# Two state loads moved behind the weight pieces, and weight casts issued in smaller steps, in a hybrid RWKV-7 and mLSTM layer

### What does this kernel compute?

```python
ada_shift, ada_scale, ada_gate = jnp.split(jax.nn.silu(c) @ w_ada + b_ada, 3, axis=-1)
h = rmsnorm(x, g_norm) * (1.0 + ada_scale[:, None]) + ada_shift[:, None]
p = h @ w_in
p_shift, z_a, qk_pre, v_b, o_b, i_b, f_b, z_b, gl_a, gl_b = split_cols(p, IN_SIZES)
prev = jnp.concatenate([shift0[:, None].astype(p.dtype), p_shift[:, :-1]], axis=1)
ps = p_shift + mu_shift * (prev - p_shift)
r, k, v, wl, al = split_cols(ps, SHIFT_SIZES)
y_a, S_T = rwkv7_mix(r, k, v, wl, al, S0, ...)
out_a = (y_a * jax.nn.silu(z_a.astype(f32))).astype(x.dtype)
buf = jnp.concatenate([conv0.astype(qk_pre.dtype), qk_pre], axis=1)
conv = conv_b + sum(buf[:, j:j + T] * conv_w[j] for j in range(CONV_W))
q_b, k_b = jnp.split(jax.nn.silu(conv), 2, axis=-1)
...
hb, C_T, n_T, m_T = mlstm_chunkwise(hds(q_b), hds(k_b), hds(v_b), i_pre, logf, C0, n0, m0)
...
merged = jax.nn.sigmoid(gl_a) * (out_a @ w_up_a) + jax.nn.sigmoid(gl_b) * (out_b @ w_up_b)
x = x + ada_gate[:, None] * (merged @ w_out)
```

### What does the change do?

After pieces 0 to 2 SyncE no longer issues the RWKV state of the first head pair but goes on to piece 5. Then comes the convolution state, which stood behind piece 4, and then pieces 6 and 7. The RWKV state is issued behind piece 9. On GpSimd the casts numbered 9 to 19 in `CASTS` (4 behind piece 0 and 7 behind piece 2 before) are issued as 2 behind piece 0, 3 behind piece 2, 3 behind piece 3 and 3 behind piece 4. `cast_of` makes a piece wait for the last cast of its group; casts 9 to 12 are group 4 (blocks 13 to 20), casts 13 to 19 group 5.

```diff
@@ pool_prologue
     g.wait_ge(*m.at("w0", 0))
-    pool_casts(k, 13)
+    pool_casts(k, 11)
     g.wait_ge(*m.at("w2", 2))
+    pool_casts(k, 14)
+    g.wait_ge(*m.at("w0", 3))
+    pool_casts(k, 17)
+    g.wait_ge(*m.at("w1", 4))
     pool_casts(k, 20)
@@ sp_S_begin
-    sp_pieces(k, 2)
-    sp.wait_ge(*m.at('ada', 23))
-    sp_S_state(k, "S", 0)
-    sp_pieces(k, 4)
+    sp_pieces(k, 5)
     sp.wait_ge(*m.at('hT', 0))
     sp.dma_start(out=k.hTf2[0:48, 0:1024], in_=k.conv0).then_inc(*m.dma('cv0'))
     sp_pieces(k, 7)
@@ sp_samples
         elif name == "qk":
             sp_pieces(k, 9)
+            k.nc.sync.wait_ge(*k.m.at('ada', 23))
+            sp_S_state(k, "S", 0)
```

### What does the profiler show before the change?

How to read it: one execution, slowest core, us unless ns; L and a number is a source line. 1 busy time by engine, 2 the same in 40 slices (tenths; PEclk the granted TensorE clock), 3 DMA queues, 4 the chain that set the end, 5 groups by cost and what they waited for, 6 DMA issues and landing times.

```text
span 1330.2 us, 38935 instructions; the slowest of 8 cores (1306.8 to 1330.2 us)
## 1 busy us (share of the span) xinstructions
PE 1086.2 (82%) x16232; PEld 893.3 (67%) x16232; DVE 926.8 (70%) x1904; ACT 752.4 (57%) x1567; POOL 207.8 (16%) x319
## 2 busy tenths in 40 slices
PE   7794095777745478899999999999989999988976
PEld 7794072665632367678778778778778777877855
DVE  0010043444452399999999999999999999999874
ACT  1000012223322497897787877878868878766552
POOL 0001011554300002112102102012110200200200
PEclk9997576657768689899999999999999999988988
DMA  9889951667514655257476567567557638637655
GB/s 229 205 182 185 137 157 27 123 130 140 149 32 172 218 165 162 73 175 228 136 267 217 150 210 258 157 220 242 169 195 250 196 111 273 212 112 231 201 166 191
DMA packets 134699, 234.50 MB, mean 176 GB/s; under 512 B 42954, under 2 KB 44235, under 8 KB 133964
## 3 DMA queue, kind: packets, MB, share of 16 engines
q1 hardware_dynamic: 130624, 210.68, 51.3%
q0 software_dynamic: 1152, 18.12, 9.4%
q10 hardware_dynamic: 2748, 3.21, 0.8%
HBM read 236.37 MB, written 31.85 MB: 202 GB/s over the span
## 4 chain that ended last, share of the span: by engine, by line
PE 51%; DVE 20%; DMA 12%; ACT 11%; issue 4%; SPq 1%; POOL 1%; DVEq 0%; ACTq 0%
PE pv L168 33%; PE pa L168 17%; DMA sb_wr<-wblk 4%; DMA sb_stg<-wblk 4%; DVE sb_acc L139 2%; DMA sb_wf<-w_ada 2%; ACT sb_junk L154 1%; DVE sb_gt L139 1%; ACT L154 1%; DMA y<-sb_xp 1%; SPq L1669 1%; DVE sb_PTp L139 1%; DMA sb_stg<-wgb 1%; DVE sb_xp L139 1%; DVE sb_oB L133 1%
## 5 line engine op out<-in xcount | busy, mean ns | idle before, releaser
L168 PE MATMUL pv<-sb_hTp,sb_wr 128*128 128x256 bf16 x1984 | 240.5, 277 | 7.5 <-DMA sb_wr<-wblk 5.3
L168 PEld LDWEIGHTS pv<-sb_hTp,sb_wr 128*128 128x128 bf16 x1984 | 191.8, 99 | 39.8 <-issue 6.0
L168 PE MATMUL pa<-sb_hTp,sb_wr 128*128 128x256 bf16 x1152 | 140.7, 278 | 5.7 <-DMA sb_wr<-wblk 3.3
L168 PEld LDWEIGHTS pa<-sb_hTp,sb_wr 128*128 128x128 bf16 x1152 | 110.4, 99 | 25.7 <-ACT sb_sg L154 3.0
L139 DVE SCALAR_TENSOR_TENSOR sb_acc<-sb_QKr,sb_pconv,sb_acc 128x256 f32<-128x256 f32 x192 | 100.4, 563 | 3.6 <-ACT sb_acc L154 0.2
L168 PE MATMUL pv<-sb_sT,sb_wf 128*128 128x17 f32 x384 | 82.5, 375 | 8.2 <-DMA sb_wf<-w_ada 7.8
L168 PEld LDWEIGHTS pv<-sb_sT,sb_wf 128*128 128x128 f32 x384 | 82.3, 333 | 8.5 <-DMA sb_wf<-w_ada 8.0
L154 ACT ACT_TABLE_LOAD x62 | 79.5, 1283 | 2.7 <-PEq L3164 1.1
L133 DVE TENSOR_TENSOR sb_TT<-sb_TT,pv 128x256 bf16<-128x256 bf16 x128 | 54.0, 422 | 13.6 <-PE pv L168 0.3
L154 ACT ACTIVATE sb_NN<-pa 128x512 bf16<-128x512 f32 (+1 forms) x110 | 58.3, 543 | 4.6 <-PE pa L168 4.6
L133 POOL TENSOR_TENSOR sb_Hm<-sb_Ht,sb_pLt 128x260 f32<-128x260 f32 x32 | 25.7, 802 | 224.3 <-DVE sb_Hp L133 224.3
(11 more groups left out here) (565 smaller groups left out, 2900.8 us busy)
## 6 DMA issues: line engine op xcount, KB each, us to landing
sb_wr<-wblk SPq DMA_DIRECT2D x272, 512.0 KB, 4.8
wblk<-wblk_in POOLq DMA_DIRECT2D x34, 512.0 KB, 11.7
sb_stg<-wblk SPq DMA_DIRECT2D x34, 512.0 KB, 6.5
sb_wf<-w_ada SPq DMA_DIRECT2D x24, 512.0 KB, 9.9
sb_xh<-xall SPq DMA_DIRECT2D x16, 512.0 KB, 5.5
sb_xp<-xall SPq DMA_DIRECT2D x16, 512.0 KB, 4.8
y<-sb_xp SPq DMA_DIRECT2D x16, 512.0 KB, 3.3
sb_HsR<-S SPq DMA_DIRECT2D x8, 256.0 KB, 4.9
```

Source lines behind the costliest of these rows:

```text
L168: return self.carry(self.h.matmul(out, **kw))
```

### How long did it take before?

| What | Value |
|---|---|
| Time, median of 3 runs | 1331.52 us (1329.97 to 1331.69) |
| Profiled execution, its own time | 1331.21 us |
| Span of the slowest core in it | 1330.2 us |
| Spans of the 8 cores | 1306.8 to 1330.2 us |
| TensorE busy | 1086.2 us, 82% |
| VectorE busy | 926.8 us, 70% |
| ScalarE busy | 752.4 us, 57% |
| GpSimd busy | 207.8 us, 16% |

### Did it help?

Change in run time: -0.74%.

The kernel takes 1320.88 us after the change (median of 6 runs, 1314.08 to 1324.71) and 1331.61 us before in the same comparison: a ratio of 0.9926, interval 0.9899 to 0.9953. It is faster by 10.7 us in medians and by about 9.9 us in the ratio. The forecast was 27 us, so the direction held and the size did not.

A forecast was written before the change was run, and what follows sets the result against it. TensorE was taken as bounded by arriving weights in the samples' first phase; qk near 159 instead of 189.5 us gains up to 31 us, less 4 for late arrivals: 27 us, so 1304.5 us, range 1293 to 1317.

The forecast's parts named there:

- the wait for block 0 goes: Samples' first phase, TensorE: piece 3 (block 0) lands near 128 instead of 164 us, right behind the third piece; at most 36 us.
- piece 4 becomes the wait: Samples' first phase: after piece 3, TensorE waits for piece 4 until near 140 us, since it shares the engines with casts.
- pieces 5 and 6 and the convolution state are in when TensorE needs them: Before qk: qk starts near 159 us or somewhat later if pieces 5 and 6, behind their casts, are in by then.
- an allowance of 4 us: Taken off the gain of up to 31 us for the convolution state or piece 6 arriving late, leaving 27 us.
- the 18.5 us that were counted from piece 4's product to qk: TensorE's time from piece 4's product at 171.0 us to qk at 189.5 us, put behind piece 4's landing near 140 us.
- what stood ahead of block 0 in SyncE's queue: The RWKV state: 11.2 us of queue time that ended at 117.3 us, to be moved out of the way.
- 31 were counted: Gain of up to 31 us at qk's start, near 159 us or somewhat later instead of 189.5.
- the gain passes through what follows: Behind the samples' first phase: the prompt keeps its length.
- The other side: Held casts delay pieces 5 to 7, SyncE delays states and stores; waits before cv, qk, r9; about 1336 us; slower 0.04.
- these 20 us as what held back pieces 5 and 6: SyncE's queue behind block 0: the convolution state's 20.3 us of issue held back pieces 5 and 6 until 153.1 us.

### Why was the prediction right in its direction and wrong in its size?

**The main cause.** Faster was right, by 10.7 us and not 27, because between 100 and 180 us this kernel waits for one backlog of weight casts (f32 to bf16, from HBM to HBM, 512 KB written by each large one), and the change left that backlog where it was. Its last large cast lands at 161.7 us before and 161.2 us after, as means of the eight cores, and what SyncE loads beside it lands right behind. On the slowest core that was block 0 before the change, at 164.2 us. After it, it was piece 5 (weights of qk), at 165.3 and 168.6 us, and the convolution state, at 169.3 us, 31 to 34 us after their issue. With the six large casts of this stretch issued later, and the three products that need them reading other blocks, the product qk started at 145.4 us on average instead of 170.5. In that kernel g4, the first product behind the gates, started at 174.4 us instead of 200.5.

**Right: the wait for block 0 goes.** It was 33.6 us on the slowest core, and the block was expected near 128 us. It was in by 121 us, together with the piece in front of it. But neither move was needed for the other: with only SyncE's new order g4 came at 201.7 us, with only the stepped casts at 199.7 us, with both at 200.5 us, from 209.8 us before. Their ratios to the kernel before were 0.9946, 0.9924 and 0.9926, with intervals that overlap.

**Wrong: piece 4 becomes the wait, and pieces 5 and 6 and the convolution state are in when TensorE needs them, for an allowance of 4 us.** Piece 4 holds the weights of the first token-major product; pieces 5 and 6 and the convolution state are what qk and the transposition in front of it need. This is the step that failed first. Piece 4 was not waited for at all: its product started at 127.9 us, where the piece was forecast near 140. TensorE was ready for the convolution state at 143 us and got it at 169.3 us: a new wait of 26.3 us on the slowest core, 20.1 to 26.3 on the eight, where 4 us were allowed. The first miss hid part of the second, which was luck: 127.9 us, the 18.5 us that were counted from piece 4's product to qk, and the 26.3 us of waiting make 172.7 us, and qk started at 173.0 us where 163 was forecast (159 and the allowance).

The prediction took what stood ahead of block 0 in SyncE's queue, the RWKV state, for the cause of its 46.7 us to the landing. That was not the whole of it. With the state moved the block came with the piece in front of it, but with the state left ahead and fewer casts beside it, it did so as well. For the convolution state it was the casts alone: with the last seven of them (casts 13 to 19) held until that state was there, its load took 7.0 us instead of 33.8. Its place in the queue mattered little: issued ahead of pieces 3 to 5, it left a wait of 19.0 us for piece 5, and the kernel's ratio stayed at 0.9925.

Why a load gets so little beside the casts can be read from the packets. After the change, from 134.5 to 163 us on the slowest core, the queue of the casts passed 181 packets and the queue of the loads 166. In bytes that is 2.63 MB against 0.34 MB, and in the engines' time 82.9% against 4.3%. The Trainium skill, page "DMA: Bandwidth & Descriptors", section "Queues, rings and completion order", says that each DMA engine takes turns between the queues that it has work for, packet by packet. The trace agrees: the counts of packets are nearly equal, and a packet of a cast held an engine about 18 times as long as one of a load.

**Wrong: the size of the gain was read from one core that stood apart.** I took qk's start at 189.5 us from the slowest core. The eight cores had it between 169.5 and 189.5 us, with a mean of 180.1. After the change they lie between 166.6 and 173.0 us, with a mean of 170.5. So qk came 16.5 us sooner for the latest core and 9.5 us for the mean, where 31 were counted.

**Nearly right: the gain passes through what follows.** From g4 to the prompt the samples took 226.2 us before and 228.2 us after, as means; this loss of 2 us was not traced to a cause. From the prompt's first transposition to the end it is 883.4 and 884.5 us. The mean span fell by 6.2 us and the slowest core's by 10.2 us, as the cores lay closer together in the profiled run after the change (1308.0 to 1320.0 us) than in the one before (1306.8 to 1330.2 us). Whether the change draws them together stays open: over its six runs the cores lay 16.1 us apart on average, but with only one half of it 21.4 and 19.1 us, against 22.8 us for the kernel before beside those.

**The other side did not come.** Held casts were to bring the idle time back in front of the transpositions of the two states and of qk, and make the kernel slower, at about 1336 us. The idle time in front of the convolution state's transposition (cv) did come, but not because the casts were held: they were still issued too early for the loads. Of the 7 casts that stood behind piece 2, the last large one was issued at 125.8 us instead of 129.9 us. The steps behind pieces 3 and 4 hold almost nothing back once these pieces come early: on the slowest core the eight large casts of the three later steps were issued within 5 us.

**What more the stretch could give.** With the six large casts moved beside the samples' head pairs, where three products then read other weights, g4 came 26.1 us sooner, and 21.0 us of it were given back before the prompt, where stores and state loads then waited beside the same casts; the ratio to the kernel before was 0.9944 (0.9907 to 0.9981). Casts 13 to 19 issued behind the convolution state kept 8.1 us at g4 and 7.7 us at the prompt's first transposition. The ratio, 0.9875, has an interval of 0.9769 to 0.9982 and leaves open whether this beats the change. The mean span of its three runs that count, 1306.9 to 1308.9 us, lies below every run of the kernel with only the convolution state early (1313.2 to 1319.6 us), which had the change's ratio. So a gain of some 8 us on top of the change is likely.

### What carries over to other kernels?

When a load takes 30 us or more to land, look at which other queue drains just before it lands, not only at what stands ahead of it in its own queue, and count the packets and bytes of both queues in that stretch. If the drain ends at the same time in every order of the loads (161.2 to 162.8 us in the three orders tried here, 161.7 us before), reordering them can gain only the work that the engine can do meanwhile. Price a removed wait by the next thing that is needed behind it, and check its landing against the backlog as well. In a kernel of eight cores, read the milestone on all of them before counting on the slowest one's wait.

### What did the runs show of the hardware?

- Six large casts (512 KB written each) take about 29 us to drain, 4.9 us each, with or without loads beside them: after the change from 134.1 us, when the cast ahead of them lands, to 163.3 us with pieces and states beside them; held back until the convolution state was there, on the slowest core of that run, from about 143 us to 172.6 us, almost alone (no packet of a load from 150 to 172 us). Whether the DMA engines or the HBM limit a cast was not tested.
- Loads beside them lose nearly everything, since the two queues pass about as many packets each and a cast's packet is larger and slower: 181 packets with 82.9% of the engines' time against 166 with 4.3%. From 138 to 157 us the counts lay between 101 and 128 for the casts and between 96 and 126 for the loads on the eight cores. The rate of all the queues shows it too, in slices of 1.5 us from 118 to 178 us after the change. Through the backlog, in the 19 slices from 134.5 to 163 us, its mean is 105 GB/s, about what the six casts write by themselves, against 221 to 369 GB/s from 163 to 173.5 us, where the large casts are done:

```profile
DMA  4899909905902900940990892094039999897002
GB/s 89 225 289 471 169 0 197 153 0 66 284 0 22 328 0 1 363 45 0 274 119 0 107 262 25 0 347 46 0 59 262 276 221 351 299 369 290 20 0 12
```

- A long time of issuing on SyncE is not a cost of the transfer itself: the convolution state took 20.3 us to issue before and 0.7 us after, and landed 36.6 and 33.8 us after its issue began. The RWKV state took 11.2 us to issue before and 1.7 us after. What lengthens the issue was not tested. The prediction read these 20 us as what held back pieces 5 and 6; without them piece 5 still landed only at 165.3 and 168.6 us.
